# A decoder block on eight cores: three steps instead of one in the limit on the queued weight stream

## The chip, the cores and the metric

The kernel runs on the 8 cores of one Trainium2 chip, all with the same program. Each core works alone on its part of the sequence; there is no communication between cores. The metric is the device time in microseconds of the slowest core. Beside the timed runs there is one profiled execution, and its trace has a record of every instruction, of semaphore updates and of DMA packets on each core.

## The reference

One layer of a hybrid decoder block, batch 1, 512 tokens, model width 1024, all in float32:

```python
h = rms_norm(x, pre_mix_g)
proj = h @ w_in                      # [q|k|v|u_pool|u_conv|gate_logits], 1024 x 5376
attn = moba_attention(q, k, v, rel_bias) @ w_attn_o
pool = pool_mixer(u_pool, w_pool_g, pool_scale) @ w_pool_o
conv = conv_module(u_conv, w_dw, b_dw, conv_ln_g, conv_ln_b) @ w_conv_o
gates = sigmoid(g_logits + b_gate)   # three gates of 1024 channels
merged = gates[0] * attn + gates[1] * pool + gates[2] * conv
x = x + rms_norm(merged @ w_out, post_mix_g)
h = rms_norm(x, pre_ffn_g)
gt, up = split(h @ w_ffn_in)         # 1024 x 5632
f = (silu(gt) * up) @ w_ffn_out      # 2816 x 1024
x = x + rms_norm(f, post_ffn_g)
```

With blocks of 256 keys and 512 tokens, the block-sparse attention reads all keys up to the query.

## The kernel before

Each core owns 64 of the 512 tokens. It computes keys and values for all tokens from `x_keys`, `w_k` and `w_v`, which it loads first, and then everything else for its own tokens alone (the convolution and the pooling also for the 32 tokens ahead of them). So with 64 rows of activations against every weight, each core reads the whole of the remaining weights once, and there is little arithmetic for each byte.

These weights come as one **stream** of 63 chunks, numbered 0 to 62, most of 1 MB (128 partitions of 8 KB). Its order is the order of use: query, convolution and pooling projections (chunks 0 to 4), the three gates (5 to 16), the branch outputs (17 to 20), the output projection (21 to 24), then the feed-forward part in three column blocks of 512, 512 and 384 by two halves, called units: first gate unit `ff0_gate` (25 to 28), first up unit `ff0_up` (29 to 32), second gate unit (33 to 36), second up unit `ff1_up` (37 to 40), third gate unit `ff2_gate` (41 to 44), third up unit `ff2_up` (45 to 48). The chunks of the third units have 768 KB. After them come the rows of the down projection: `down` (49 to 57, 1 MB each), `down_end` (58 to 60, 512 KB) and `down_cut` (61 and 62, 256 KB).

The chunks go into a ring of 16 slots of 1 MB in SBUF. SyncE (SP) issues all of them in order, one DMA each, from one loop (L272 to L291). Each chunk's DMA is spread over the core's 16 DMA engines and raises the semaphore of its slot, `ring_full[slot]`, by 16 in all, one for each engine. Before it issues chunk c, SP waits at L276 until TensorE has used chunk c - 16, which frees the slot (`chunk_used`). From chunk `PACED` on it also waits at L290 until an earlier chunk b has landed:

```python
                if c >= PACED:

                    b = landed_first(c)
                    sp.wait_ge(ring_full[b % SLOTS], 16 * slot_uses(b))
                sp.dma_start(ring[:, slot, 0:kk * width], stream[name][i]).then_inc(ring_full[slot], 16)
```

`landed_first(c)` (L93) counts back from chunk c, c included, as many chunks as fit into `IN_FLIGHT` KB, and returns the one before these. So at most 3072 KB of the stream are queued or moving at a time once the limit applies; before, it applies from chunk 45 (`ff2_up`) to the end. Ahead of chunk 57 SP also issues four small loads of `gain_ffn`.

TensorE waits for a chunk at L697 and multiplies with it at L691, the line of `halves`, for every unit: the 64 columns of activations are loaded as weights and 512 columns of the chunk stream past. A unit's result goes through tanh on ScalarE and products on VectorE to `ff`, is turned on TensorE (L927) and then multiplied with the down chunks in the order: units 0 and 1, turn of 0, unit 2, turn of 1, down chunks of block 0, turn of 2, the other down chunks. At the end the squares are summed, the norm is taken and `out` is stored.

Of the kernel before, what the change touches and what calls it, by code (L numbers as in the profile page):

```python
# [63 lines left out]
STREAM = ([("q", 4, 512)] * 2 + [("conv", 4, 512)] * 2 + [("pool", 8, 256)] +  # L64
          [("gate_pool", 2, 1024)] * 4 + [("gate_conv", 2, 1024)] * 4 + [("gate_attn", 2, 1024)] * 4 +
          [("branch", 2, 1024)] * 4 + [("out", 2, 1024)] * 4 +
          [(f"ff{u}_{part}", 2, 2 * n) for u, (_, n) in enumerate(FF_UNITS) for part in ("gate", "up") for _ in range(4)] +
          [("down", 2, 1024)] * 9 + [("down_end", 1, 1024)] * 3 + [("down_cut", 1, 512)] * 2)
FIRST, AFTER = {}, {}
# [16 lines left out]
SLOTS = 16  # L86


IN_FLIGHT = 3072
PACED = FIRST["ff2_up"]  # L90


def landed_first(c):  # L93

    kb, b = 0, c
    while b >= 0 and kb + STREAM[b][1] * STREAM[b][2] // 2 <= IN_FLIGHT:
        kb += STREAM[b][1] * STREAM[b][2] // 2
        b -= 1
    return b
# [5 lines left out]
def build(nc, x_keys, w_k, w_v, stream, pad_in, gate_rows_in, gain_rows_in, vecs, pool_share, rel_bias, onehot_in, w_pool_g, out):  # L105
# [84 lines left out]
    with ExitStack() as ctx:  # L190
# [70 lines left out]
        def _(sp):  # L261
# [9 lines left out]
            for c, (name, kk, width) in enumerate(STREAM):  # L271
                i = seen[name] = seen.get(name, -1) + 1  # L272
                slot = c % SLOTS
                if c >= SLOTS:

                    sp.wait_ge(chunk_used, c - SLOTS + 1)  # L276
                elif c >= SLOT_K:

                    sp.wait_ge(kv_step, 4 * (c - SLOT_K + 1))
                if c == FIRST["down_end"] - 1:  # L280

                    sp.wait_ge(gain_ffn_zero, 1)
                    sp.dma_start(gain_ffn[0:P:16, 0:384], gain_rows_in[:, 1, 0:384]).then_inc(gain_ffn_full, 16)
                    sp.dma_start(gain_ffn[0:P:32, 384:480], gain_rows_in[0:8:2, 1, 384:480]).then_inc(gain_ffn_full, 16)
                    for r in range(2):
                        sp.dma_start(gain_ffn[32 * r:P:64, 480:HALF], gain_rows_in[2 * r:8:4, 1, 480:HALF]).then_inc(gain_ffn_full, 16)
# [5 lines that stand above are left out]
# [789 lines left out]
```

## Time and profile before

| | |
|---|---|
| time before, median of 3 runs | 217.42 us (216.41 to 217.92) |
| the profiled execution, its own time | 216.91 us |
| its span on the slowest core (core 6) | 215.1 us |
| spans of the 8 cores | 212.4 to 215.1 us |
| TensorE busy, share of the span | 199.8 us, 93% |
| read from HBM on a core | 67.37 MB, 314 GB/s over the span |
| DMA queue of SP, share of the 16 DMA engines | 92.7% |

The span runs from the first to the last instruction of a core; the execution's own time is longer by what lies around it. Matmuls are pipelined and their ends are modelled, so the busy share of 93% doesn't say by itself what sets the end. The DMA columns give the mean busy share of the core's 16 DMA engines and the bytes moved in a stretch.

### The profile page before, as it was taken

How to read it: one execution, taken by the hardware profiler on the slowest of the kernel's cores; microseconds unless marked ns; L12 is line 12 of the kernel's file. 1: busy time of each engine (PE TensorE's matmuls, PEld its weight loads, DVE VectorE, ACT ScalarE, POOL GpSimd, SP SyncE). 2: the span in 40 equal slices, each digit the busy share in tenths (PEclk: the TensorE clock that was granted, in tenths of full speed). 3: DMA queues.
4: the chain of work that ended last, by engine and by line, in shares of the span. 5: the costliest groups of instructions: out<-in, count | busy, mean ns of one | idle time of the engine just before them, and what ended most of it. 6: DMA issues, size and time to landing. Idle time of an engine off the chain costs nothing.

```text
span 215.1 us, 2059 instructions; the slowest of 8 cores (212.4 to 215.1 us)
## 1 busy us (share of the span) xinstructions
PE 199.8 (93%) x809; PEld 79.1 (37%) x809; DVE 43.8 (20%) x102; ACT 40.9 (19%) x81; POOL 35.5 (17%) x54
## 2 busy tenths in 40 slices
PE   8999999999999999999997959999999999678691
PEld 3344444444435363536332313333333443122220
DVE  0041000034400069952053040011011011000103
ACT  4346705201006065312211020010011001000001
POOL 7654500010006009751000010010000000000001
PEclk9999999999999999999999986888888888888887
DMA  5999999999999999999999999999999799999951
GB/s 144 278 310 353 352 332 346 349 347 335 374 323 342 323 363 324 344 350 326 338 349 335 344 341 347 326 323 326 341 324 344 234 301 308 311 323 351 327 216 49
DMA packets 12662, 68.17 MB, mean 317 GB/s; under 512 B 2051, under 2 KB 3052, under 8 KB 5996
## 3 DMA queue, kind: packets, MB, share of 16 engines
q1 hardware_dynamic: 11120, 67.39, 92.7%
q10 hardware_dynamic: 1020, 0.54, 0.9%
q0 software_dynamic: 512, 0.11, 0.3%
q8 instruction: 6, 0.10, 0.2%
q14 instruction: 4, 0.03, 0.1%
HBM read 67.37 MB, written 0.26 MB: 314 GB/s over the span
## 4 chain that ended last, share of the span: by engine, by line
PE 62%; issue 34%; DVE 2%; POOL 1%; ACT 1%; POOLq 0%; DVEq 0%
PE bank L691 23%; PE bank L741 13%; PE bank L726 13%; PE bank L777 5%; PE bank L718 3%; PE bank L840 1%; PE bank L819 1%; PE bank L810 1%; PE bank L762 0%; PE bank L894 0%; DVE mix_a L636 0%; PE bank L754 0%; DVE mix_b L635 0%; ACT junk L485 0%; POOLq L190 0%
## 5 line engine op out<-in xcount | busy, mean ns | idle before, releaser
L691 PE MATMUL bank<-ring,xT 128*64 128x512 f32 (+1 forms) x192 | 48.2, 672 | 0.2 <-DVE xT L657 0.2
L691 PE MATMUL bank<-ring,ffT 128*64 128x512 f32 (+1 forms) x92 | 25.2, 686 | 5.4 <-DMA ring<-in_down_dram 4.8
L741 PE MATMUL bank<-kv_raw,x_raw 128*128 128x512 f32 x64 | 28.2, 594 | 0.0
L726 PE MATMUL bank<-x_raw,kv_raw 128*128 128x512 f32 x64 | 27.9, 594 | 0.0
L691 PEld LDWEIGHTS bank<-ring,xT 128*64 128x64 f32 x192 | 16.3, 160 | 29.7 <-issue 29.7
L691 PE MATMUL bank<-ring,h_own 128*64 128x512 f32 (+1 forms) x128 | 25.2, 542 | 0.0
L726 PEld LDWEIGHTS bank<-x_raw,kv_raw 128*128 128x128 f32 x64 | 12.2, 192 | 15.8 <-issue 15.8
L741 PEld LDWEIGHTS bank<-kv_raw,x_raw 128*128 128x128 f32 x64 | 12.0, 190 | 14.5 <-issue 14.3
L691 PEld LDWEIGHTS bank<-ring,ffT 128*64 128x64 f32 x92 | 6.5, 153 | 23.0 <-DMA ring<-in_down_dram 9.5
L691 PEld LDWEIGHTS bank<-ring,h_own 128*64 128x64 f32 x128 | 9.1, 137 | 13.8 <-issue 12.7
L392 ACT ACTIVATE kv_raw<-kv_raw,vec 128x512 f32<-128x512 f32 x16 | 10.9, 720 | 9.6 <-DMA kv_raw<-in_w_k_dram 8.9
L376 POOL TENSOR_TENSOR stat<-stat 128x1 f32<-128x1 f32 x1 | 0.6, 570 | 70.8 <-DVE stat L641 70.8
L777 PE MATMUL bank<-ring,h_own 128*96 128x512 f32 (+1 forms) x32 | 10.7, 488 | 0.0
L334 POOL TENSOR_TENSOR ss<-ss,sq 128x512 f32<-128x512 f32 x6 | 7.7, 1280 | 5.8 <-ACT sq L401 5.2
L496 ACT ACTIVATE ff_tanh<-bank,stat 128x512 f32<-128x512 f32 (+1 forms) x3 | 2.0, 652 | 32.5 <-PE bank L691 20.8
L691 PE MATMUL bank<-ring,mixT 128*64 128x512 f32 x32 | 7.6, 628 | 0.0
L777 PEld LDWEIGHTS bank<-ring,h_own 128*96 128x96 f32 x32 | 5.1, 163 | 4.8 <-issue 4.1
L502 ACT ACTIVATE ffT<-bank 128x512 f32<-128x512 f32 (+1 forms) x3 | 1.7, 563 | 25.6 <-PE bank L927 25.6
L718 PE MATMUL bank<-ones 128*128 128x512 f32 x6 | 5.4, 1076 | 1.1 <-DVE ones L526 1.1
L531 DVE COPY h_own<-x_raw 128x96 f32<-128x96 f32 x8 | 3.2, 417 | 14.9 <-DMA x_raw<-in_x_keys_dram 14.9
L258 POOL TENSOR_TENSOR taps<-u_conv,vec 128x1984 f32<-128x1984 f32 x1 | 4.1, 4105 | 12.1 <-DVE u_conv L575 12.1
L538 DVE TENSOR_REDUCE stat<-bank 128x4 f32<-128x512 f32 x1 | 0.7, 692 | 26.0 <-PE bank L749 26.0
(155 smaller groups left out, 138.7 us busy)
## 6 DMA issues: line engine op xcount, KB each, us to landing
ring<-in_down_dram SPq DMA_DIRECT2D x9, 1024.0 KB, 9.3
ring<-in_ff_gate_dram SPq DMA_DIRECT2D x8, 1024.0 KB, 20.3
ring<-in_ff_up_dram SPq DMA_DIRECT2D x8, 1024.0 KB, 23.2
ring<-in_gate_pool_dram SPq DMA_DIRECT2D x4, 1024.0 KB, 32.4
ring<-in_gate_conv_dram SPq DMA_DIRECT2D x4, 1024.0 KB, 33.9
ring<-in_gate_attn_dram SPq DMA_DIRECT2D x4, 1024.0 KB, 18.8
ring<-in_branch_dram SPq DMA_DIRECT2D x4, 1024.0 KB, 13.8
ring<-in_out_dram SPq DMA_DIRECT2D x4, 1024.0 KB, 13.8
```

What stands on the lines that cost most here:

```text
L258: return engine.tensor_tensor(taps[c][:, :, :], windows, w, ALU.mult)
L334: pool.tensor_tensor(ss[:, :], ss[:, :], sq[:, k, :], ALU.add).then_inc(sq_added, 1)
L392: act.activation(kv_raw[:, i, :], kv_raw[:, i, :], ACT.Copy, scale=vec[:, k:k + 1]).then_inc(w_scaled, 1)
L531: dve.tensor_copy(h_own[:, k, :], x_raw[:, k, NEAR_TOK - 1::-1]).then_inc(near_kept, 1)
L691: ins = pe.matmul(dst[64 * h:64 * h + 64, 0:n], lhsT, w[:, h * n:(h + 1) * n], start=start, stop=stop)
L718: pe.matmul(bank[7][:, :], ones[:, :], ones[:, :].unsqueeze(1).broadcast_to([P, 4, P]), start=True, stop=True)
L726: ins = pe.matmul(bank[p][:, :], kv_raw[:, k, p * P:(p + 1) * P], x_raw[:, k, :], start=k == 0, stop=k == KT - 1)
L741: ins = pe.matmul(bank[4 + t][:, :], x_raw[:, k, toks], kv_raw[:, KT + k, :], start=k == 0, stop=k == KT - 1)
L777: ins = pe.matmul(dst[0:NEAR_TOK, 0:n], near[k], w[:, i, :], start=k == 0, stop=k == KT - 1)
L810: ins = pe.matmul(bank[4 + 2 * g + odd][64 * half:64 * half + 64, :], qT[r, QT_PLACE[p], :], kT[r, p, :], start=True, stop=True)
L819: ins = pe.transpose(bank[4 + p][:, k * P:(k + 1) * P], prob[:, p, k * P:(k + 1) * P], ident[:, :])
L840: ins = pe.matmul(bank[ATTN_BANK[i]][64 * odd:64 * odd + 64, p * OWN:(p + 1) * OWN], v_tok[:, k, head * HEAD:(head + 1) * HEAD], probT[:, ...
```

## The change

The limit starts earlier and comes in three steps. From the second up unit (chunk 37) it is 6144 KB, from the third gate unit (chunk 41) 4608 KB, and from the first down chunk (chunk 49) 3072 KB.

```diff
-IN_FLIGHT = 3072
-PACED = FIRST["ff2_up"]
+PACED = FIRST["ff1_up"]
 
 
 def landed_first(c):
 
+    limit = 6144 if c < FIRST["ff2_gate"] else 4608 if c < FIRST["down"] else 3072
     kb, b = 0, c
-    while b >= 0 and kb + STREAM[b][1] * STREAM[b][2] // 2 <= IN_FLIGHT:
+    while b >= 0 and kb + STREAM[b][1] * STREAM[b][2] // 2 <= limit:
         kb += STREAM[b][1] * STREAM[b][2] // 2
         b -= 1
     return b
```

Worked out from the two versions, this is the chunk b whose landing SP awaits before it issues chunk c:

| chunks c | before: b | after: b |
|---|---|---|
| 37, 38, 39, 40 (`ff1_up`) | none | 31, 32, 33, 34 |
| 41, 42, 43, 44 (`ff2_gate`) | none | 37, 37, 38, 39 |
| 45, 46, 47, 48 (`ff2_up`) | 41, 42, 43, 44 | 40, 40, 41, 42 |
| 49, 50, 51, 52 (`down`) | 46, 47, 48, 49 | 46, 47, 48, 49 |
| 53 to 62 | 50 to 56 | the same |

## Rows read from the trace of the kernel before

**Rows 1.** Spans and mean granted TensorE clock of the cores.

```profile
core 0: 212.4 us, clock 0.915
core 1: 214.4 us, clock 0.911
core 2: 214.1 us, clock 0.984
core 3: 212.7 us, clock 0.970
...
core 6: 215.1 us, clock 0.913
```

**Rows 2.** Waits of TensorE on core 2: us in total, times, longest us.

```profile
PE bank L691 <- DMA ring<-in_down_dram: 10.2, 8, 2.0
PE bank L691 <- DMA ring<-in_ff_up_dram: 2.7, 4, 1.2
```

**Rows 3.** Windows of core 6: engines' busy time, clock, DMA share, GB/s.

```profile
145.00:157.00 12.00, 12.00 (x48) 3.81 (x46) 0.76 (x2) 0.69 (x1) 0.00 (x0) 0.81 1.00 332
157.00:166.00 9.00, 9.00 (x38) 3.01 (x36) 1.43 (x2) 0.60 (x1) 0.00 (x0) 0.81 0.96 332
166.00:172.00 6.00, 6.00 (x34) 2.50 (x32) 0.00 (x0) 0.19 (x1) 0.00 (x0) 0.81 0.73 247
172.00:190.00 18.00, 16.14 (x71) 5.40 (x67) 1.17 (x2) 0.99 (x2) 0.00 (x0) 0.81 0.98 306
209.00:215.20 6.20, 1.32 (x10) 0.60 (x6) 1.79 (x5) 0.69 (x2) 0.57 (x1) 0.78 0.13 42
```

**Rows 4.** The same windows on core 0 (one) and core 4 (two).

```profile
core 0: us, PE busy (x) PEld busy (x) DVE busy (x) ACT busy (x) POOL busy (x), PEclk, DMA share, GB/s
166.00:172.00 6.00, 6.00 (x32) 2.48 (x30) 0.00 (x0) 0.42 (x1) 0.00 (x0) 0.81 0.97 332
...
core 4: us, PE busy (x) PEld busy (x) DVE busy (x) ACT busy (x) POOL busy (x), PEclk, DMA share, GB/s
157.00:166.00 9.00, 9.00 (x37) 2.86 (x34) 0.92 (x2) 0.69 (x1) 0.00 (x0) 0.81 0.91 306
166.00:172.00 6.00, 6.00 (x33) 2.55 (x33) 0.52 (x1) 0.60 (x1) 0.00 (x0) 0.81 0.87 297
```

**Rows 5.** Timeline of SP on core 6: start, us from first to last issue.

```profile
119.59 5.96 SPq L291 DMA_DIRECT2D ring<-in_ff_up_dram  x4
132.57 6.69 SPq L291 DMA_DIRECT2D ring<-in_ff_gate_dram  x4
157.00 7.89 SPq L291 DMA_DIRECT2D ring<-in_ff_up_dram  x4
169.60 21.42 SPq L291 DMA_DIRECT2D ring<-in_down_dram  x8
```

**Rows 6.** Single issues of chunks 37, 40, 48, 49 on core 6 and their landing.

```profile
L291 SPq DMA_DIRECT2D ring<-in_ff_up_dram x1: 328/328/328, 119.6 to 119.6; - x1
...
DMA to landing us min/median/max: 25.5/25.5/25.5
...
L291 SPq DMA_DIRECT2D ring<-in_ff_up_dram x1: 328/328/328, 125.2 to 125.2; - x1
...
DMA to landing us min/median/max: 29.8/29.8/29.8
...
L291 SPq DMA_DIRECT2D ring<-in_ff_up_dram x1: 327/327/327, 164.6 to 164.6; - x1
...
DMA to landing us min/median/max: 8.6/8.6/8.6
...
L291 SPq DMA_DIRECT2D ring<-in_down_dram x1: 327/327/327, 169.6 to 169.6; - x1
...
DMA to landing us min/median/max: 7.1/7.1/7.1
```

**Rows 7.** Rate of core 6 from 160 to 180, one number each half microsecond.

```profile
GB/s 319 356 307 356 307 356 332 295 307 418 332 356 356 418 381 393 283 319 258 160 86 49 49 209 131 389 279 311 344 426 393 360 311 180 213 311 360 295 311 295
```

## The prediction

> **What bounds the kernel now.** I read the cores first [rows 1]. The two cores whose TensorE had the higher granted clock (0.984 and 0.970) end at 214.1 and 212.7 us, among the six cores at 0.91 that end between 212.4 and 215.1. A kernel bound by TensorE would show a gap between the two sorts of core; there is none, so something else sets the end. The waits of core 2, one of the fast-clocked pair, name it: 10.2 us on the down chunks and 2.7 us on the up chunks [rows 2]. Every core waits for weights at the end.
>
> The windows show where the stream of weights is slow [rows 3]. On core 6, the slowest, it runs at 332 GB/s from 145 to 166, falls to 247 GB/s in 166 to 172, and stays at 306 GB/s until 190; from 209 on almost nothing moves (42 GB/s) and the tail of the last multiplies, the norm and the store follows. TensorE is busy for 6.00 of 6.00 us inside the hole, but for only 16.14 of 18.00 us after it: on this core the hole is paid a little later. Other cores say what the hole is worth [rows 4]. Core 0 has none (332 GB/s in 166 to 172) and ends 2.7 us earlier than core 6 (212.4 against 215.1); core 4 has a flatter one in two stretches (306, then 297) and ends at 215.0. So the end follows the hole, and the whole question is what the change does to it.
>
> **What the change removes, adds and moves.** No byte, matmul or DMA is added. Chunks 37 to 44 (the second up unit, the third gate unit) get a wait on SP that they did not have; chunks 45 to 48 (third up unit) wait for an earlier chunk than before, so for less; chunks 49 to 62 keep their wait exactly. What stands behind SP's wait is only the rest of the stream and, much later, the four small gain loads ahead of the last full down chunk; ACT and POOL issue nothing in this stretch that is moved. I count the wait instructions themselves at nothing: eight more of them on a queue that spends most of the stretch from 119.6 to 169.6 between its 16 issues, in groups of 6 to 8 us [rows 5]. If that cover were gone, each would delay one issue, which matters only where the queue is nearly empty.
>
> How much earlier or later are the issues? Chunk 37 was issued at 119.6 and landed 25.5 us later, at 145.1 [rows 6]. At 332 GB/s, 25.5 us are 8.5 MB ahead of it and in it, so the limit of 6 MB (6.29 million bytes, 18.9 us) does bind: its issue moves from 119.6 to about 145.1 - 18.9 = 126.2. Chunk 41 now waits for chunk 37, so it goes from 132.6 [rows 5] to 145.1. Chunk 45 now waits for chunk 40, which landed at 125.2 + 29.8 = 155.0 [rows 6], so it goes from 157.0 to 155.0, two us earlier. The issues move by up to 12 us; the question is whether a landing moves.
>
> A later issue costs nothing as long as every DMA engine still has work when the new chunk reaches it. I call the cover of a chunk what is issued but not landed when its wait ends, in us at 332 GB/s (a chunk of 1 MB is 3.16 us, one of 768 KB 2.37 us). In the kernel before, chunks 45 to 48 have three chunks of 768 KB as cover, 7.1 us, and chunk 49 has two, 4.7 us. The trace shows what each does: under 7.1 us core 6 has no hole in 157 to 166 (332 GB/s) and core 4 a small one (306 GB/s, worth (332 - 306) / 332 x 9 = 0.7 us) [rows 3, 4]; under 4.7 us core 6 has its large one, (332 - 247) / 332 x 6 = 1.5 us. After the change the covers are: chunks 37 to 40 five chunks of 1 MB, 15.8 us; 41 three, 9.5 us; 42 to 44 between 10.3 and 11.9 us; 45 9.5 us; 46 to 48 11.9 us; 49 again 4.7 us. The smallest new one, 9.5 us, is above the 7.1 us that left at most a small hole. So the added waits cost nothing between 119 and 166 (from both sides: no gain on core 6, which has no hole there; up to 0.7 us of gain on a core like 4; a loss only if some engine were 9.5 - 7.1 = 2.4 us further ahead than on core 4). I take 0.
>
> What remains is the hole itself. Chunk 49 waits for chunk 46 in both kernels, with chunks 47 and 48, 1.5 MB, still to land, and yet the stream almost stops: 86, 49 and 49 GB/s in the half microseconds from 170.0 [rows 7]. Most engines had therefore finished their shares of 47 and 48 while the last one still worked on 46, and the new chunk takes time to reach them: it landed 7.1 us after its issue [rows 6], of which 3.2 us are its own transfer. The Trainium skill, in "DMA: Bandwidth & Descriptors", section "Why a DMA increments its semaphore by 16 and not by 1", states that a transfer runs on up to 16 engines that finish independently, and that only the full count says that all of it landed. The trace agrees with that (49 GB/s while 1.5 MB is outstanding); by that rule a limit counted in landed chunks is counted by the slowest engine, which speaks against the looser limit in the third up unit: it leaves the fast engines their lead up to the point where 3 MB cuts in. Rival B below is that rule carried to its end; here I only size the small part that the rows show. In the kernel before, chunk 48 landed 8.6 us after its issue [rows 6], while its own 2.37 us and its cover of 7.1 us make 9.5 us at 332 GB/s: the slowest engine had caught up by some 0.9 us under the 3 MB limit, before the hole. With 4.5 MB there this catching up falls to chunk 49 and lengthens the hole. Bounds: 0 (the rate was 332 GB/s during that catching up, so it may as well happen in the hole) to 0.9 us (all of it is new idle time). The near row is the full rate, so I take the lower third, 0.3 us.
>
> The stretch after the hole, 306 GB/s in 172 to 190 [rows 3], is worth (332 - 306) / 332 x 18 = 1.4 us. All its waits are the same in both kernels, so I leave it as it is.
>
> Sum: 0 + 0.3 + 0 = +0.3 us on the profiled execution, 216.91 to 217.2. That execution lies 0.5 us below the median of the three timed runs, 217.42, so in terms of the median: 217.7.
>
> **The rivals.** *A, the steps dissolve the hole.* If the hole comes from the fall from an unlimited queue to 3 MB, with only four chunks in between, three steps could narrow the lead of the fast engines little by little, and the slow cores would look like core 0. For it: cores 0 and 6 run the same program, and one has no hole, so it is not built in. Price: 215.1 - 212.4 = 2.7 us, no more, because core 0 is then bound by its TensorE at the 0.81 clock (busy for 6.00 of 6.00 us [rows 4]); 217.4 - 2.7 = 214.7. Against it: a limit narrows a lead only if the fast engines run dry under it, and covers of 9.5 us and more don't do that; the one step that bites, at the first down chunk, is unchanged. Half of it (the hole alone, 1.5 us) gives 215.9.
>
> *B, slower: the hole doubles.* The place is the first down chunk. The four third-up chunks of before were a step to 3 MB of their own; with that gone, the whole lead of the fast engines is taken back at one chunk. If this is idle time and not catching up, the hole grows by its own size, 1.5 us, and the slow stretch that follows it by its own, 1.4 us: +2.9 us, 220.3. It decides over my forecast when the rate in the 6 us around the first down chunk falls under about 165 GB/s on the slowest core ((6 - 3) / 6 x 332). For it: 49 GB/s under the same wait now. Against it: 332 GB/s while the catching up went on before.
>
> *C, the change does nothing.* The waits move only SP's issues, and all landings stay: 217.4. For it: the covers above.
>
> **How the numbers follow.** My forecast, +0 to +0.9 us with 0.3 likeliest, has a chance of 0.54; C, which a measurement cannot tell from it, 0.17; A 0.14; B 0.15. The three timed runs of before span 216.41 to 217.92, and about 1% (2.2 us) is what a measurement of this kernel can tell from no change. Of A, 0.02 go to the half gain of 215.9, which is within 1%, so faster by over 1% has 0.12. Of B, 0.03 go to a hole that grows by less than 2.2 us, so slower by over 1% has 0.12; 0.76 remain for within 1%. The range must leave out no more than 2 in 10: it goes from 215.5 (the half gain of A, less the 0.4 us by which medians here differ) to 219.7 (just over 1% slower, the near end of B), with about 0.1 beyond each end.
>
> **What would show it.** In the changed kernel SP should issue the second up unit from about 126 on and the third gate unit from about 145, with the stream still at 330 GB/s or more in 120 to 166 on core 6; the third up unit should go out from about 155; the first down chunk at 169 to 171, with a hole as deep as before or somewhat deeper behind it; 300 to 320 GB/s after it; and the spans of the cores should again follow their holes. I am wrong if the stream falls under 320 GB/s between 126 and 166 (the covers are too small), if the hole at the first down chunk is gone on the cores that had it (A), or if it is twice as large (B).

## The result and the profile after

The changed kernel takes 218.71 us (median of 11 runs) against 217.92 us for the kernel before, measured beside it. The ratio is 1.0066, with a 95% interval from 1.0041 to 1.0091: slower by about 1.4 us (0.0066 x 217.4), in the direction of the forecast and inside its range, but well over the 0.3 us that I had put on it and over its bound of 0.9. Runs that a slower state of the chip disturbed are left out of every ratio here, so I quote ratios rather than medians. The profiled execution took 218.56 us, with a span of 216.7 us on core 0.

The cores first, as in [rows 1]:

```profile
core 0: 216.7 us, clock 0.882
core 1: 214.5 us, clock 0.882
core 2: 212.9 us, clock 0.997
...
core 4: 213.5 us, clock 0.978
...
core 6: 215.2 us, clock 0.989
```

Cores 0 and 1 have the same clock and end 2.2 us apart; core 6, with a high one, ends later than core 1. The clock alone still doesn't set the end. Core 2 waits for the same things as in [rows 2] (us in total, times, longest us):

```profile
PE bank L691 <- DMA ring<-in_down_dram: 9.9, 9, 1.9
PE bank L691 <- DMA ring<-in_ff_up_dram: 2.6, 4, 1.0
```

SP's timeline on core 0 answers [rows 5] (start, us from first to last issue):

```profile
126.93 9.91 SPq L291 DMA_DIRECT2D ring<-in_ff_up_dram  x4
145.68 6.81 SPq L291 DMA_DIRECT2D ring<-in_ff_gate_dram  x4
155.74 5.54 SPq L291 DMA_DIRECT2D ring<-in_ff_up_dram  x4
170.47 20.80 SPq L291 DMA_DIRECT2D ring<-in_down_dram  x8
```

All three limits bind. From the slowest core of the one execution (6) to that of the other (0), the second up unit goes out 7.3 us later than before, the third gate unit 13.1 us later, the third up unit 1.3 us earlier, and the first down chunk 0.9 us later. The windows of core 0 (engines' busy time, clock, DMA share, GB/s), as in [rows 3]:

```profile
145.00:157.00 12.00, 12.00 (x50) 3.93 (x48) 1.59 (x3) 0.69 (x1) 0.95 (x3) 0.81 1.00 336
157.00:166.00 9.00, 9.00 (x38) 2.89 (x36) 0.69 (x1) 0.69 (x1) 0.00 (x0) 0.81 1.01 332
166.00:172.00 6.00, 6.00 (x28) 1.92 (x26) 0.60 (x1) 0.00 (x0) 0.00 (x0) 0.81 0.61 220
172.00:190.00 18.00, 18.00 (x86) 6.99 (x88) 1.32 (x3) 1.78 (x3) 0.00 (x0) 0.81 0.97 316
```

On this core TensorE, at the 0.81 clock, is not far from being the bound itself (18.00 of 18.00 us busy after the hole); it waits for the last down chunks alone:

```profile
PE bank L691 <- DMA ring<-in_down_end_dram: 1.1, 1, 1.1
...
PE bank L691 <- DMA ring<-in_down_dram: 0.2, 1, 0.2
```

Up to 166 the stream runs at its full rate, with the new waits in force. Then comes the hole, the stretch around the first down chunk in which the stream almost stops. It is deeper than on the slowest core before: 220 against 247 GB/s. The same stretch in half microseconds from 160, which answers [rows 7]:

```profile
GB/s 307 369 332 320 381 393 344 344 356 332 295 369 283 393 369 344 307 270 221 148 111 86 61 49 61 262 123 393 393 426 426 377 442 393 377 311 295 262 377 229
```

The rate falls under 150 GB/s at 169.5 and stays there until 172.5, 3 us; before it was under 150 from 170.0 to 171.5, and once more at 172.0. And a chunk of the third up unit now sits longer in the queue. Chunk 48, as in [rows 6]:

```profile
L291 SPq DMA_DIRECT2D ring<-in_ff_up_dram x1: 328/328/328, 160.9 to 160.9; - x1
...
DMA to landing us min/median/max: 12.8/12.8/12.8
```

It landed 12.8 us after its issue (8.6 before), at 173.7, half a microsecond later than before though it was issued 3.7 us earlier.

### The profile page after: what moved, and what is told of

The parts are those of the page before. It is cut to its first block, busy times and chain, and to the rows that moved or that the text cites. A ratio compares the mean times of both kernels' runs of the same rounds, so it can differ in the third digit from the quotient of the medians.

```text
span 216.7 us, 2067 instructions; the slowest of 8 cores (212.9 to 216.7 us)
## 1 busy us (share of the span) xinstructions
PE 204.8 (94%) x809; PEld 81.1 (37%) x809; DVE 44.5 (21%) x102; ACT 40.9 (19%) x81; POOL 35.5 (16%) x54
## 4 chain that ended last, share of the span: by engine, by line
PE 58%; issue 31%; DMA 5%; DVE 2%; SPq 1%; ACT 1%; POOL 1%; POOLq 0%; DVEq 0%
PE bank L691 25%; PE bank L741 13%; PE bank L726 10%; DMA kv_raw<-in_w_k_dram 5%; PE bank L777 5%; PE bank L840 1%; PE bank L819 1%; PE bank L810 1%; PE bank L894 1%; SPq L266 1%; PE bank L762 0%; DVE mix_a L636 0%; PE bank L754 0%; SPq L267 0%; DVE mix_b L635 0%
## 5 line engine op out<-in xcount | busy, mean ns | idle before, releaser
L691 PE MATMUL bank<-ring,h_own 128*64 128x512 f32 (+1 forms) x128 | 28.3, 595 | 0.0
L691 PE MATMUL bank<-ring,ffT 128*64 128x512 f32 (+1 forms) x92 | 24.2, 681 | 1.3 <-DMA ring<-in_down_end_dram 1.1
L691 PEld LDWEIGHTS bank<-ring,h_own 128*64 128x64 f32 x128 | 9.9, 146 | 15.7 <-issue 14.5
L691 PEld LDWEIGHTS bank<-ring,ffT 128*64 128x64 f32 x92 | 7.0, 154 | 17.3 <-issue 12.0
L691 PE MATMUL bank<-ring,mixT 128*64 128x512 f32 x32 | 8.6, 702 | 0.0
L531 DVE COPY h_own<-x_raw 128x96 f32<-128x96 f32 x8 | 3.7, 480 | 14.9 <-DMA x_raw<-in_x_keys_dram 14.9
```

Source lines behind the costliest of these rows:

```text
L531: dve.tensor_copy(h_own[:, k, :], x_raw[:, k, NEAR_TOK - 1::-1]).then_inc(near_kept, 1)
L691: ins = pe.matmul(dst[64 * h:64 * h + 64, 0:n], lhsT, w[:, h * n:(h + 1) * n], start=start, stop=stop)
```

## The experiments

All kernels differ from the kernel before in `landed_first` and `PACED` alone; in the short diffs, `limit` is the limit in KB for chunk c, and chunks 41, 45 and 49 begin the third gate unit, the third up unit and the down chunks. The table gives, for each kernel, the mean over the eight cores of the rate in three windows (from the rows of the windows view); the lead of the fast engines at chunk 48 and at the last chunk (in us), worked out from the trace as the time from the first to the last of the sixteen updates that a chunk's landing makes to its semaphore, one for each DMA engine, mean of the cores; the time of the last landing (us), mean of the cores; and the ratio of times to the kernel before.

| kernel | 157-166 | 166-172 | 172-190 | lead at 48 | lead at 62 | last landing | ratio (95%) |
|---|---|---|---|---|---|---|---|
| before | 329 | 298 | 321 | 3.3 | 2.0 | 207.7 | 1 |
| changed | 338 | 274 | 316 | 4.4 | 2.1 | 208.6 | 1.0066 (1.0041 to 1.0091) |
| changed, again | 336 | 250 | 310 | 4.8 | 2.0 | 209.2 | 1.0085 (1.0048 to 1.0123) |
| loose up unit only | 332 | 280 | 316 | 4.6 | 2.0 | 208.3 | 1.0035 (1.0006 to 1.0064) |
| early waits only | 327 | 300 | 325 | 3.0 | 2.0 | 207.5 | 1.0012 (0.9987 to 1.0037) |
| changed, soft entry | 338 | 332 | 326 | 5.0 | 2.5 | 207.6 | 0.9979 (0.9939 to 1.0018) |
| soft entry | 319 | 337 | 332 | 3.5 | 2.5 | 207.5 | 0.9994 (0.9959 to 1.0030) |
| soft entry, again | 314 | 333 | 328 | 3.6 | 2.5 | 207.7 | 0.9993 (0.9961 to 1.0025) |
| no limit | 336 | 349 | 337 | 4.9 | 4.8 | 207.7 | 1.0014 (0.9983 to 1.0045) |
| slow narrowing | 329 | 333 | 336 | 3.4 | 2.6 | 207.2 | 0.9962 (0.9934 to 0.9991) |
| slow narrowing, again | 324 | 333 | 334 | 3.3 | 2.5 | 207.4 | 0.9989 (0.9959 to 1.0018) |
| wide down | 322 | 330 | 338 | 3.6 | 3.6 | 207.9 | 0.9979 (0.9942 to 1.0015) |
| deeper hole | 329 | 243 | 300 | 3.2 | 1.5 | 209.3 | none |
| deeper hole, again | 328 | 254 | 293 | 3.3 | 1.7 | 210.0 | 1.0120 (1.0056 to 1.0183) |

All columns but the ratio come from one profiled execution of each kernel. Five of them (before, soft entry twice, deeper hole twice) have the same waits up to chunk 48, and their rates in 157 to 166 still lie between 314 and 329 GB/s; a difference of that size between two rows says little by itself.

**The parts of the change.** First the third up unit alone with 4.5 MB:

```diff
+    limit = 4608 if c < FIRST["down"] else 3072
```

> Only the third part of the change: the limit starts at the third up unit as before, at 4608 KB instead of 3072, and is 3072 KB from the first down chunk. If the loss comes from the lead that the looser limit leaves to the hole at the first down chunk (my theory), this kernel is as slow as the changed one, 1.004 to 1.009 of before, and the rate in the 6 us from 166 falls on the slow cores to 220 to 240 GB/s. If the loss comes from the new waits at chunks 37 to 44 (rival), it runs as before, 0.998 to 1.002.

Measured 1.0035 (1.0006 to 1.0064). Its slowest core (0, span 215.2 us):

```profile
core 0: us, PE busy (x) PEld busy (x) DVE busy (x) ACT busy (x) POOL busy (x), PEclk, DMA share, GB/s
157.00:166.00 9.00, 7.02 (x40) 2.42 (x38) 0.75 (x1) 0.60 (x1) 0.00 (x0) 1.00 1.00 337
166.00:172.00 6.00, 3.79 (x22) 1.11 (x18) 0.55 (x1) 0.58 (x1) 0.00 (x0) 1.00 0.67 229
```

The full rate ahead of the hole and 229 GB/s in it: the picture of the changed kernel. The ratio, just under the 1.004 to 1.009 that I expected, is about half the changed kernel's, and the intervals overlap. Three of its cores are at 222 to 240 GB/s in the hole, the others higher. The other two parts alone:

```diff
+PACED = FIRST["ff1_up"]
+    limit = 6144 if c < FIRST["ff2_gate"] else 4608 if c < FIRST["ff2_up"] else 3072
```

> Only the first two parts of the change: 6144 KB from the second up unit, 4608 KB from the third gate unit, but 3072 KB from the third up unit as before. My theory: covers of 9.5 us and more leave no engine dry, so 0.998 to 1.002 of before and 330 GB/s or more in 120 to 157. Rival: 1.004 to 1.009, with a stretch below 320 GB/s there.

Measured 1.0012 (0.9987 to 1.0037), no difference that can be told, with a hole no deeper than before (mean rate 300 against 298). By their times alone the two parts can't be told apart, since their intervals overlap. But the loosened third up unit alone is slower than before, with a deeper hole (mean rate 280), so it is the likely seat of the loss; the eight new waits of chunks 37 to 44 cost nothing measurable, at most 0.8 us by the upper end of the interval (0.0037 x 217).

**The hole as the way of the loss.** Next, the changed kernel with a wider limit in the down chunks:

```diff
-    limit = 6144 if c < FIRST["ff2_gate"] else 4608 if c < FIRST["down"] else 3072
+    limit = 6144 if c < FIRST["ff2_gate"] else 4608 if c < FIRST["down"] else 3840
```

> The changed kernel with one thing else: 3840 KB instead of 3072 from the first down chunk, so that the covers at chunks 49, 50 and 51 are 7.1, 7.9 and 8.7 us instead of 4.7, 5.5 and 6.3. If the whole loss of the change runs through the hole at the first down chunk (theory), it is gone: 0.997 to 1.002 of before, with 320 GB/s or more in 166 to 172 on all cores. If the loss has another source in the new waits (rival), it stays at 1.004 to 1.009.

Measured 0.9979 (0.9939 to 1.0018), and on the same chip the changed kernel itself once more:

> The changed kernel again, on the chip and beside the runs of before that the other three share: 1.004 to 1.009 by the first measurement.

1.0085 (1.0048 to 1.0123). The intervals are apart: one number, the limit from chunk 49 on, takes the whole loss away. (It moves the waits of chunks 49 to 51 and of 58, 60 and 61 one landing earlier.) The slowest core of the one (core 1, span 215.5 us) has no hole,

```profile
core 1: us, PE busy (x) PEld busy (x) DVE busy (x) ACT busy (x) POOL busy (x), PEclk, DMA share, GB/s
166.00:172.00 6.00, 6.00 (x24) 1.63 (x20) 0.00 (x0) 0.00 (x0) 0.00 (x0) 0.81 0.99 338
172.00:190.00 18.00, 18.00 (x90) 7.32 (x90) 1.92 (x3) 1.77 (x3) 0.00 (x0) 0.81 1.00 319
```

while that of the other (core 4, span 217.7 us) has one, and a lower rate behind it:

```profile
core 4: us, PE busy (x) PEld busy (x) DVE busy (x) ACT busy (x) POOL busy (x), PEclk, DMA share, GB/s
...
166.00:172.00 6.00, 4.05 (x24) 1.15 (x20) 0.55 (x1) 0.58 (x1) 0.00 (x0) 1.00 0.69 259
172.00:190.00 18.00, 12.75 (x50) 3.92 (x52) 0.62 (x1) 0.60 (x1) 0.00 (x0) 0.81 0.94 297
```

My expectation of 320 GB/s or more on all cores missed on two of them (301 and 317).

**What a hole costs.** The kernel before with chunk 49 held back one landing longer:

```diff
+    limit = 2048 if c == FIRST["down"] else 3072
```

> The kernel before with 2048 KB instead of 3072 at the first down chunk alone: chunk 49 waits for chunk 47, one landing later, with a cover of 2.4 us instead of 4.7. It prices the hole: 49 goes out about 2 us later. If a hole is paid once the slowest engine has nothing left to catch up (theory), nearly all of the 2 us are paid, 1.005 to 1.010 of before. If a hole is given back by the lead that it closes (rival), 0.998 to 1.003.

The first timing gave no ratio; the two runs that count took 218.59 and 219.37 us.

> The kernel before with 2048 KB at the first down chunk alone, again, because its first timing had too few undisturbed runs for a ratio. Theory: 1.005 to 1.010 of before; rival, the hole is given back: 0.998 to 1.003.

1.012 (1.0056 to 1.0183), from two runs: 2.6 us (0.012 x 217.4), by the interval 1.2 to 4.0. In the two profiled executions chunk 49 goes out 2.1 and 2.5 us later than before (171.0 and 171.4 against 168.9, mean of the cores), and the last landing comes 1.6 and 2.3 us later. Its slowest core (4, span 217.4 us), in half microseconds from 160:

```profile
GB/s 283 356 369 295 332 307 246 246 381 344 320 356 332 197 270 356 283 307 295 320 295 258 123 74 49 139 66 180 311 328 377 344 344 197 279 164 262 262 279 279
```

From 171.0 to 173.5 it is under 150 GB/s, and around 177 to 180 the rate is still 164 to 279. Most of the delay is paid, perhaps all of it; that it is given back is out.

**Without a hole, and without a limit.** The kernel before with a wider limit from the first down chunk on, which softens the entry into the down chunks. Beside chunks 49 to 51, which the expectation names, it also lets 58, 60 and 61 go out one landing earlier:

```diff
+    limit = 3072 if c < FIRST["down"] else 3840
```

> The other way round: 3072 KB in the third up unit as before, 3840 KB from the first down chunk, so that chunk 49 waits for chunk 45 instead of 46, 50 for 46 and 51 for 47 (covers 7.1, 7.9 and 8.7 us at 332 GB/s), and from chunk 52 on the waits are as before. If the hole is idle time under a cover that is too small, it shrinks to a third or less on all cores and the time falls by 0.8 to 2 us, 0.991 to 0.996 of before. Rival: the hole is only put off until chunk 52, or the bytes are not lost because the last engine uses the time to catch up, and the time stays within 0.998 to 1.002.

0.9994 (0.9959 to 1.0030). The hole is gone (its slowest core, 4, span 214.8 us),

```profile
166.00:172.00 6.00, 3.66 (x22) 1.17 (x20) 0.55 (x1) 0.58 (x1) 0.00 (x0) 1.00 1.01 347
172.00:190.00 18.00, 13.15 (x57) 4.11 (x55) 0.61 (x1) 1.04 (x2) 0.00 (x0) 0.91 0.98 316
190.00:200.00 10.00, 5.81 (x26) 1.51 (x25) 0.61 (x2) 0.05 (x1) 0.00 (x0) 1.00 1.00 318
```

and the time is as before: what the hole no longer takes is taken elsewhere, in part in 190 to 200, where the mean rate is 321 GB/s against 338 before (0.5 us). The rival was right, my theory of the hole as pure loss was not. Since the wider limit gains nothing here and takes the whole loss from the changed kernel, the loss needs both: the looser third up unit and the unchanged tight limit behind it. And without any limit:

```diff
+PACED = len(STREAM)
```

> No limit at all: only free slots hold the stream back. There is no hole, and the rate stays at 330 GB/s until the last chunks; but the lead of the fast engines, some 4 to 6 us, stays to the end, and the last landings come that much after the first. If a hole is dearer than a lead at the end, the time is 0.990 to 0.998 of before; if the lead costs more (the rival, and what I hold likelier), 1.003 to 1.012.

1.0014 (0.9983 to 1.0045), between the two expectations and with its interval reaching into the second. The slowest core (1, span 214.4 us) runs at the full rate to the end:

```profile
166.00:172.00 6.00, 4.38 (x24) 1.45 (x24) 0.56 (x1) 0.58 (x1) 0.00 (x0) 1.00 1.01 343
172.00:190.00 18.00, 11.36 (x54) 3.41 (x52) 0.61 (x1) 0.60 (x1) 0.00 (x0) 1.00 0.99 340
190.00:200.00 10.00, 6.44 (x29) 1.85 (x27) 0.73 (x2) 0.49 (x1) 0.00 (x0) 1.00 0.99 336
```

but its sixteen engines finish far apart: the mean lead at the last chunk is 4.8 us, against 2.0 before. The first engine has its share of the last chunk at 202.9 us and before at 205.7 (means of the cores); the last engine has it at 207.7 in both. So the whole limit of the kernel before, hole included, gains and loses nothing that can be measured: the rate that it gives up is that of the fast engines, it buys a smaller lead, and the slowest engine ends at the same time.

**Narrowing slowly.** If so, a narrowing that is spread out might buy the lead more cheaply:

```diff
+PACED = FIRST["ff2_gate"]
+    limit = 3072 if FIRST["ff2_up"] <= c < FIRST["down"] else 3840
```

> The narrowing spread over more chunks: 3840 KB in the third gate unit, 3072 KB in the third up unit, 3840 KB from the first down chunk; covers of 9.5, 8.7, 7.9 and 7.1 us at chunks 41 to 44, 7.1 us at 45 to 49, then 7.9, 8.7 and 6.3 us. If closing the lead is cheap while no engine is long without work (theory), the lead is small when the down chunks come, no hole opens, and the time is 0.993 to 0.999 of before. Rival, from the runs without a hole and without a limit, both at the time of before: the time in which fast engines stand still is given back one for one by the lead that it closes, and this kernel, too, runs at 0.998 to 1.002.

0.9962 (0.9934 to 0.9991), the only version that measured faster than the kernel before. I ran it again with two neighbours:

> The kernel with the slow narrowing again (3840, 3072, 3840 KB), beside the soft entry alone, to tell what the four chunks of the third gate unit add. If the gain of its first measurement is real, 0.993 to 0.999 of before again; if it was the draw of one chip (rival), 0.999 to 1.002.

0.9989 (0.9959 to 1.0018).

> The soft entry alone (3072 KB in the third up unit, 3840 KB from the first down chunk) again, beside the slow narrowing. By its first measurement 0.996 to 1.002; if the narrowing in the third gate unit adds something (theory), it is slower than the slow narrowing by 0.002 or more, otherwise the two are equal.

0.9993 (0.9961 to 1.0025): level with the slow narrowing beside it, so the narrowing in the third gate unit adds nothing that can be told.

```diff
+PACED = FIRST["ff2_gate"]
+    limit = 3840 if c < FIRST["ff2_up"] else 3072 if c < FIRST["down"] else 4096
```

> As the slow narrowing, but 4096 KB from the first down chunk to the end, so that no cover in the down chunks falls under 9.5 us at chunk 49 and 50 and then stays at 9.5 us (three chunks of 1 MB) where it was 6.3. The narrowing ends at chunk 48; the rate in 190 to 200, 311 to 336 GB/s in the first measurement of the slow narrowing, should be 330 or more. If that rate is what counts (theory), 0.991 to 0.997 of before; if the lead, left at about 3.4 us instead of 2.6 at the end, costs as much (rival), 0.996 to 1.001.

0.9979 (0.9942 to 1.0015), with 336 GB/s in 190 to 200 as expected and a lead of 3.6 us at the end; the interval reaches into the ranges of both theory and rival. (Chunk 50 waits for 46 here, with a cover of 7.9 us and not the 9.5 of the expectation.) The gain of the slow narrowing was not confirmed by the second measurement, whose interval includes 1. No version is shown to beat the kernel before; the ones without a hole measured from 0.9962 to 1.0014 of it, all of them below the 1.0066 and 1.0085 of the changed kernel, though the interval of the kernel without a limit just touches that of the changed one.

## Why the prediction was right, and where it was not

The range of 215.5 to 219.7 held because it reached to the near end of rival B. The forecast inside it, 0 to 0.9 us with 0.3 likeliest, did not.

*What bounds the kernel:* right in the main that the stream sets the end and not TensorE's clock. The clock is not nothing, though: over the 57 executions of the kernel before on which the experiments' ratios rest, a core with a mean granted clock under 0.93 ends at 214.2 us on the mean, one above 0.96 at 213.7. And the sentence "So the end follows the hole" failed. I had read it from the cores of one execution. Without any limit there is no hole, and the cores still differ in the same way: cores 0 and 7 of that run, with leads of 3.3 and 3.5 us at chunk 40, end at 212.6 and 212.1 us; cores 1 and 3, with 6.6 and 5.3, at 214.4 and 214.3 (core 4 is the exception: 3.7 at chunk 40, 4.6 at the last, and 214.1). In the kernel before, core 0, which had no hole, was also one of the two with the smallest lead (3.8 us at chunk 40, core 3 has 3.6, the others 4.8 to 6.8). A small lead goes with both, the shallow hole and the early end. In eleven of the table's fourteen executions the lead at chunk 40 and the span of a core go together over the eight cores (correlation 0.62 to 0.87; 0.28, -0.05 and -0.15 in the other three). The lead is the likelier common cause, though no run changed it by itself. What is shown is that the hole was not the cause of these differences: rival A's price of 2.7 us, read from it, was paid out by none of the kernels without a hole.

*The issues:* right. I had 126.2, 145.1 and 155.0 us for the three units; the trace has 126.93, 145.68 and 155.74. The reckoning by covers held: with 9.5 us and more, no core of the changed kernel is under 324 GB/s in the windows 120 to 145, 145 to 157 and 157 to 166, in either execution, and the early waits alone are at 1.0012. It was also right that the unchanged wait at chunk 49 would keep the hole, and that the looser limit in the third up unit would deepen it. One reading was wrong: the 7.1 us from the issue of chunk 49 to its landing, less 3.2 us of its own transfer, are not what a new chunk needs to reach an engine. On core 6, fourteen engines were through with chunk 48 at 169.4 to 170.7 us and two at 172.9 and 173.2; on these two, chunk 49 stood behind chunk 48 for up to 3.6 us after its issue at 169.6. What the dry engines waited for is shorter: the rate is back over 200 GB/s at 171.5, 1.9 us after the issue. (And SP has thirteen issues from 119.6 to 169.6, not 16, which changes nothing.)

*The size:* the term of +0.3 us, bounded by 0 and 0.9, was mis-sized; the two measurements give 1.4 and 1.8 us. Three things were wrong in it. I took the lower third, because the rate of 332 GB/s during the catching up seemed to say that it could as well happen in the hole; the deeper hole at 1.012 says that time added to the hole is paid for the most part. The changed kernel's deeper hole bought nothing either: its lead at the last chunk is that of before (2.1 and 2.0 us against 2.0). I sized the catching up from one chunk of one core (0.9 us); the leads say that the kernel before closes 1.6 us between chunks 40 and 48 (4.9 to 3.3, mean of the cores) and the changed one 0.7 and 0.5 (5.1 to 4.4, 5.3 to 4.8), so that about a microsecond more is left to the hole. And I left 172 to 190 as it was, while the hole now reaches into it: in 172 to 174 the mean rate is 345 GB/s before and 273 and 294 in the changed kernel. By the table's rates, the hole grew by (298 - 274) / 332 x 6 = 0.4 us and (298 - 250) / 332 x 6 = 0.9 us, and the loss in 172 to 190 by (321 - 316) / 332 x 18 = 0.3 us and (321 - 310) / 332 x 18 = 0.6 us: 0.7 and 1.5 us. Against them stand (338 - 329) / 332 x 9 = 0.2 us and (336 - 329) / 332 x 9 = 0.2 us that the looser limit gains in 157 to 166. The last landing moved by 0.9 and 1.5 us, from 207.7 to 208.6 and 209.2. The remaining 0.5 and 0.3 us are not accounted for; these figures are means of the cores in one execution each, and the time is the slowest core's.

*Rival B* had the right mechanism. The Trainium skill's rule ("DMA: Bandwidth & Descriptors", "Why a DMA increments its semaphore by 16 and not by 1") that the engines finish independently and only the full count says that all has landed is borne out by the leads: 4.4 us between the first and the last of the sixteen updates at chunk 48. On core 0 the stream is down to 148 GB/s before the last update of chunk 46, at 170.0 us, ends SP's wait, and at 49 to 111 GB/s for 2.5 us more, until chunk 49 reaches the dry engines. B's price of 2.9 us was not reached (1.4 and 1.8 us, and 2.7 us at the upper end of the second interval, 1.0123), nor its sign of under 165 GB/s: the slowest cores are at 220 and 259. On the slowest core the hole is worth (332 - 220) / 332 x 6 = 2.0 us, against 1.5 before; by the means of the cores it grew from 0.6 us to 1.0 and 1.5 us, which is nearer to B. The truth lies between the forecast and B.

*Rival A* failed in the changed kernel, for the reason given: the step that bites was not changed. *Rival C* is out: the interval of the ratio excludes 1, so a measurement tells apart less than the 1% that I had assumed.

## What to carry to other kernels

A limit on a queue that is counted in landed transfers is counted by the slowest DMA engine: work out for each issue how many microseconds of stream are still queued when its wait ends, and take off it the lead of the fast engines. On core 6 before, a cover of 4.7 us less a lead of 3.8 us (173.2 - 169.4, chunk 48) left them 0.9 us of work, while the rate came back only 1.9 us after the issue: fourteen of sixteen engines ran dry together. Loosening a limit ahead of an unchanged tight one moves narrowing onto the tight one, and there it was paid. A limit without such a step avoids that loss; that it gains anything over no limit at all is not shown here. And when cores differ in one execution, look for what they differ in earlier before pricing the later symptom: a kernel without the symptom, here one without any limit, is the cheap test.

## What the runs showed of the hardware

The sixteen DMA engines of a core are 2.6 to 7.0 us apart by chunk 40 (the eight cores of the fourteen profiled executions of the table), with much variation from core to core and execution to execution; it is there from the first chunks (1.9 to 3.8 us at chunk 0 in the kernel before). Where it comes from was not tried.

In 172 to 190 the mean rate is between 310 and 325 GB/s in the five measurements with a hole by the kernel before's or the changed kernel's wait, 300 and 293 with the deeper hole, and 326 to 338 in every kernel without one. Part of this is the hole itself, which can end after 172: in 172 to 174 the mean is 227 and 187 GB/s with the deeper hole. From 174 to 190 the three groups are closer, at 312 to 322, 308 and 307, and 324 to 340 GB/s. What stays is a second, flat dip some 8 us after the hole. In 178 to 182 the mean is 303 GB/s before and 276 and 268 with the deeper hole, although all waits from chunk 50 on are the same in the two kernels; the DMA share is 0.99 before and 0.97 and 0.95 with the deeper hole, so most engines have work and move it more slowly. From 186 on all of them are back at 326 GB/s or more. Why is open. The kernels without a hole have wider limits at chunks 50 and 51 too, so their higher rate can't be put down to the missing hole alone.
